# Two units of the third projection between the first loop and the gating's first products

**Profile.** One profiled execution on the slowest core, in us unless ns is written; L12 is line 12 of the kernel. 1 busy time (PEld: TensorE's weight loads), 2 busy tenths in 40 slices (PEclk: granted clock), 3 DMA queues, 4 the chain that ended last, 5 costly groups with the idle time before them and its releaser, 6 DMA issues.

```text
span 1318.1 us, 17180 instructions; the slowest of 8 cores (1305.4 to 1318.1 us)
## 1 busy us (share of the span) xinstructions
PE 1120.4 (85%) x5372; PEld 488.7 (37%) x5372; DVE 508.3 (39%) x759; ACT 633.9 (48%) x960; POOL 133.5 (10%) x126
## 2 busy tenths in 40 slices
PE   3467797667787777777899999999999999999997
PEld 0133343233222222223444444444444444444443
DVE  5788433233554346666334346651110010011002
ACT  5866564353565656666222225787126306504610
POOL 2267542000000000000101000000000000000000
PEclk9889998787997979999999999999999999999999
DMA  8268666971332549314996455566125224314301
GB/s 251 79 105 178 107 132 157 132 158 59 118 121 89 183 131 213 104 64 133 206 142 78 67 80 208 180 220 224 48 96 179 88 85 160 129 64 139 133 16 48
DMA packets 110342, 168.21 MB, mean 128 GB/s; under 512 B 23083, under 2 KB 72461, under 8 KB 108943
## 3 DMA queue, kind: packets, MB, share of 16 engines
q1 hardware_dynamic: 61904, 132.25, 30.2%
q0 software_dynamic: 48352, 34.87, 19.3%
HBM read 157.92 MB, written 54.53 MB: 161 GB/s over the span
## 4 chain that ended last, share of the span: by engine, by line
PE 69%; issue 9%; ACT 8%; DVE 8%; DMA 4%; DVEq 0%; ACTq 0%; SPq 0%
PE ps L858 17%; PE ps L843 16%; DVE arena L1181 6%; PE ps L603 5%; PE ps L806 4%; PE ps L810 4%; DMA dz<-arena 3%; PE ps L821 2%; PE ps L796 2%; PE ps L800 2%; ACT arena L1022 2%; ACT arena L887 2%; PE ps L716 2%; PE ps L717 2%; ACT arena L890 1%
## 5 line engine op out<-in xcount | busy, mean ns | idle before, releaser
L843 PE MATMUL ps<-arena 128*128 128x512 bf16 x1024 | 225.6, 379 | 3.2 <-ACT arena L1131 1.9
L858 PE MATMUL ps<-arena 128*128 128x512 bf16 x1024 | 221.7, 379 | 0.0
L1178 DVE TENSOR_TENSOR arena<-ps,arena 128x1024 bf16<-128x1024 f32 (+1 forms) x128 | 122.4, 957 | 199.6 <-ACT arena L887 102.6
L887 ACT ACTIVATE arena<-ps 128x512 bf16<-128x512 f32 (+1 forms) x208 | 124.1, 597 | 138.4 <-PE ps L806 88.3
L1190 DVE RECIPROCAL stats<-stats 128x1 f32<-128x1 f32 (+2 forms) x58 | 9.3, 161 | 395.2 <-ACT stats L887 395.2
L858 PEld LDWEIGHTS ps<-arena 128*128 128x128 bf16 x1024 | 100.2, 98 | 120.8
L843 PEld LDWEIGHTS ps<-arena 128*128 128x128 bf16 x1024 | 99.3, 98 | 122.3 <-issue 5.5
L890 ACT ACTIVATE tabj<-ps 128x1024 bf16<-128x1024 f32 x32 | 32.8, 1024 | 211.2 <-PE ps L858 198.4
L603 PE MATMUL ps<-arena 128*128 128x512 bf16 x384 | 107.4, 431 | 14.5 <-DVE arena L1181 9.0
L887 ACT ACTIVATE ps<-ps 128x512 f32<-128x512 f32 x128 | 74.7, 583 | 47.8 <-PE ps L843 47.4
L472 POOL TENSOR_TENSOR arena<-arena 128x512 f32<-128x512 f32 x64 | 80.0, 1250 | 72.3 <-ACT arena L887 67.4
(11 more groups left out here) (141 smaller groups left out, 1370.9 us busy)
## 6 DMA issues: line engine op xcount, KB each, us to landing
arena<-wff_bf_scratch SPq DMA_DIRECT2D x64, 512.0 KB, 3.3
arena<-x SPq DMA_DIRECT2D x32, 512.0 KB, 14.1
dk<-arena SPq DMA_DIRECT2D x32, 256.0 KB, 4.4
wff_bf_scratch<-w_ff POOLq DMA_DIRECT2D x16, 512.0 KB, 8.1
arena<-dk SPq DMA_DIRECT2D x32, 256.0 KB, 4.0
dz<-arena SPq DMA_DIRECT2D x32, 256.0 KB, 2.5
arena<-dz SPq DMA_DIRECT2D x32, 256.0 KB, 3.3
bd<-arena SPq DMA_DIRECT2D x32, 256.0 KB, 2.2
```

What stands on the lines that cost most here:

```text
L843: m = pe.matmul(psb(ff1_bank(tb, f)), w1b[n % 3][:, k, (f % 2) * 128:(f % 2) * 128 + 128], hnT[:, k, tb * 512:(tb + 1) * 512], start=(k == ...
L858: m = pe.matmul(psb(2 * s + half), fT[:, f, q * 128:(q + 1) * 128], wff2[:, f, half * 512:(half + 1) * 512], start=(f == 0), stop=(f == 31))
L887: return ac.activation(out=o, in_=in_, func=func, bias=bias, scale=scale)
L1178: return ve.tensor_tensor(out=o, in0=a, in1=b, op=op)
```

**Old kernel.**

| | before |
|---|---|
| time, median of 3 runs | 1326.04 us |
| profiled execution, own time | 1319.62 us |
| its span, slowest core (core 1) | 1318.1 us |
| spans of the eight cores | 1305.4 to 1318.1 us |
| TensorE busy | 1120.4 us, 85% of the span |
| ScalarE busy | 633.9 us, 48% |
| VectorE busy | 508.3 us, 39% |
| chain that ended last, share of TensorE | 69% |
| of ScalarE, of VectorE, issue, DMA | 8%, 8%, 9%, 4% |

**Reference program.**

```python
xn = rmsnorm(h, g_pre_mix)
p = xn @ w_in                     # gating u, v | hyena x1, x2, v | branch gates
p_a, p_b, p_g = split(p)
y_a = spatial_gating(gelu(p_a), ...) @ w_out_a   # 128x128 mixing inside chunks
pc = short_conv(p_b, conv_w, conv_b)             # width 3 along the sequence
x1, x2, v = split(pc)
z = x1 * bidir_fft_conv(v, filter_0, skip_0)
z = x2 * bidir_fft_conv(z, filter_1, skip_1)
y_b = z @ w_out_b
h = h + rmsnorm((sigmoid(g_a) * y_a + sigmoid(g_b) * y_b) @ w_o, g_post_mix)
# then a squared-ReLU MLP of width 4096
```

**Modification.** The diff takes the products, passes, transposes and copies of units 22 and 23 out of the loop on all three engines and puts them at the head of `first_result`. Unit 23 uses the PSUM banks 0 and 1 in place of 5 and 6, so that its products need not wait for unit 22's passes; as these banks hold the loop's filter products, TensorE waits there for the last of their copies (`lp_ke`).

```diff
--- before.py
+++ after.py
@@ -35,7 +35,8 @@
 partner = lambda s: s ^ 1 if s < 14 else s
 ALAG = 5
 
-hy_bank = lambda u: 0 if 4 <= u < 18 and u % 2 == 0 else 5
+
+hy_bank = lambda u: 0 if 4 <= u < 18 and u % 2 == 0 or u == 23 else 5
 
 
 X_AT = [i + 1 if i < 8 else i + 2 for i in range(NT)]
@@ -595,7 +596,7 @@
                 if tg2 == 0:
                     if u % 8 == 0:
                         pe.wait_ge(hy_wb[g], 32)
-                    wait_past(pe, hy_ob, u - 1 if 4 <= u < 18 else u)
+                    wait_past(pe, hy_ob, u - 1 if 4 <= u < 18 or u == 23 else u)
                     if u == 4:
                         pe.wait_ge(f_h, 64)
                 t0 = half * 1024 + tg2 * 512
@@ -694,9 +695,9 @@
                         loop_inverse(0, g - 2)
                     if g < 32:
                         loop_products(0, g)
-                    if g < 24 and g % 4 < 2:
+                    if g < 16 and g % 4 < 2:
                         hy_half(18 + g // 4, g % 4)
-                    if g % 8 in (0, 2) and g < 32:
+                    if g % 8 in (0, 2) and g < 24:
                         hy_trans(16 + 2 * (g // 8) + g % 8 // 2)
 
             def inverse_step_two(m):
@@ -746,6 +747,12 @@
                     gate_trans(2 * j - 3)
 
             def first_result():
+                pe.wait_ge(lp_ke, 32)
+                for u in (22, 23):
+                    hy_half(u, 0)
+                    hy_half(u, 1)
+                hy_trans(22)
+                hy_trans(23)
                 pe.wait_ge(lp_ea, 32)
                 for t in range(4):
                     gate_slot(t)
@@ -1034,9 +1041,9 @@
                         loop_evict_b(0, g - 2)
                     if g < 32:
                         loop_evict_k(0, g)
-                    if g < 24 and g % 4 == 2:
+                    if g < 16 and g % 4 == 2:
                         hy_unit(18 + g // 4)
-                    if g % 8 in (1, 3) and g < 32:
+                    if g % 8 in (1, 3) and g < 24:
                         hy_copy(16 + 2 * (g // 8) + g % 8 // 2)
 
             def gate_in(i):
@@ -1073,6 +1080,10 @@
                     gate_copy(2 * j - 3)
 
             def first_result():
+                hy_unit(22)
+                hy_unit(23)
+                hy_copy(22)
+                hy_copy(23)
                 for t in range(4):
                     gate_slot(t)
                 for n2 in range(18):
@@ -1363,7 +1374,7 @@
                 for g in range(32):
                     if g < 32:
                         loop_product(0, g)
-                    if g < 24 and g % 4 >= 2:
+                    if g < 16 and g % 4 >= 2:
                         hy_unit(18 + g // 4, g % 4 - 2)
 
             def gate_nm(i):
```

**Effect.** Change in run time: +0.76%.

| | before | after |
|---|---|---|
| time, median of 11 runs each | 1324.69 us | 1336.39 us |
| ratio after to before, 95% interval | | 1.0076 (1.0055 to 1.0098) |
| profiled execution, own time / span of its slowest core | 1319.62 / 1318.1 us | 1336.39 / 1334.8 us |
| mean span of the eight cores of that execution | 1313.8 us | 1325.7 us |

The kernel is slower by 0.76%, 10 us by that ratio; the two medians lie 11.7 us apart. The page after, slowest core (core 3): share of busy time, granted clock in 40 slices, the chain's first shares, and groups by line with busy time and mean of one.

A forecast was written before the change was run, and what follows sets the result against it. It took the bound to be a chain of handoffs between TensorE, ScalarE and VectorE, no engine full, ahead of the second loop. Gating 17.2 us later, minus 8.1 (loop) and 1 (loads): 8 us slower, 1334 us, range 1327 to 1340.

The forecast's parts named there:

- The loop loses two units and ends 8.1 us earlier: First loop: eight steps with two units and transposes take 26.7 us, eight bare ones 18.6, so it ends 8.1 earlier.
- The moved products need not wait for the last eviction and take 9.5 us: Turn behind the first loop: the 32 moved products start near 421.5 and take 9.5 us, the first ones slow.
- Nothing hides the drain of unit 23: 4.4 us to the transposes, 4.6 more to the gating: Turn, behind the moved products: passes and edge columns 4.4 us, then transposes and copies 4.6, all exposed before the gating.
- The idle makes the gating's first products slow again: Gating in the turn: over 4 us of idle ahead slows its first products, so nothing comes back there.
- Some 1 us comes back, as the inverse's loads have had more time: Turn, at the inverse: its loads have had more time, so some 1 us may come back.
- The way to a time that isn't slower, that the rest of the turn takes the drain in: Turn: evictions and loads pace its rest, which takes in the drain's 9 us: 1327 us; chances same 0.32, faster 0.06.
- the gating's later start: Turn: the gating starts at 440.0 (421.5 + 9.5 + 4.4 + 4.6), 17.2 us later than before the change.

The follow-up runs named there:

- one experiment: Changed kernel with units 22 and 23 left out of loop and turn: median 1321.8 us, ratio to before 0.9976 (0.9944 to 1.0008), mean span 1309.3 us.

**Why the prediction was right, and which of its terms were off.**

The forecast was 8 us slower, 1334 us, in a range of 1327 to 1340; measured were 10 us (ratio 1.0076), 1336.39 us. The forecast stood on a time before of 1326.04 us, from 3 runs; over 11 runs it is 1324.69. The main cause is the exposed chain of waits behind the moved units: with the same two units' products in the turn but their passes, transposes and copies left out, the kernel took 1318.5 us, 0.4% less than before; with them it takes 0.76% more. The mean spans of the cores are 1310.8 and 1325.2 us, so this chain costs 14.4 us (12.6 in the turn of the profiled executions), and the products 1.5 against a kernel that leaves both units out (1309.3 us; 3.3 in the turn).

- **The loop loses two units and ends 8.1 us earlier**, since eight steps with two units take 26.7 us and eight bare ones 18.6. Right where the units had stood: the twelve steps that lost products or transposes went from 39.0 to 31.0 us on the mean of the cores, and the bare ones kept their 9.3 us for four. The whole loop went from 104.6 to 97.3 us (7.3), as the sixteen steps ahead took 0.8 us more.
- **The moved products need not wait for the last eviction and take 9.5 us.** The start was right, the size too high: 7.9 us on the mean of the cores, from 7.07 where the clock was still up to 9.63 on one core. More important, they were priced as if they were lost in full. Alone in the turn, without their passes, transposes and copies, they lengthened it by 3.3 us (64.5 against 61.2): they start in the wait at the end of the loop, and with no idle between them and the gating the gating's products take 3.5 us in place of 5.2.
- **Nothing hides the drain of unit 23: 4.4 us to the transposes, 4.6 more to the gating.** Right, a little low in its first part, and the term that decides. The trace has 4.9 us from the end of the products to the first transposes and 4.6 from there to the gating. In all, the gating starts 16.0 us later relative to the loop's end (18.1 against 2.1), where 17.2 was forecast.
- **The idle makes the gating's first products slow again.** Right: 5.8 us from gating to inverse (5.6 before), against 3.5 with no idle ahead of it. With 32 idle products in the waits the clock stayed up, the turn was 3.4 us shorter and the mean span 3.9 us; so the clock is about a quarter of the chain's cost (3.4 of 12.6 us in the turn; two standard errors of the 3.9 are 2.1), and the waits and the work in them the rest.
- **Some 1 us comes back, as the inverse's loads have had more time.** Wrong: from gating to second loop the turn takes 59.0 us after and 58.8 before. In the trace before, on core 1, the inverse's first product (at 428.11) follows the gating's last (427.90) without idle, so it did not wait for its load even then, and more time for the load had nothing to give.
- **The way to a time that isn't slower, that the rest of the turn takes the drain in.** It did not happen by itself: that stretch kept its length. It takes an order for it. With the gating's first products ahead of the transposes the kernel took 1328.4 us (ratio 1.0023), and 7.2 of the 16.2 us of the turn were gone.

That the sum came out as near as it did is in part luck, through errors of opposite sign: about 1 us too much for the gating's later start, against 1 us of return that never came and 0.8 us too much for the loop. Together they give 8.9 us in place of 8. The mean spans grew by 9.6 us over all runs, of which loop and turn explain 8.9 in the profiled executions; the rest lies in stretches that scatter more than that, and stays open.

**What to carry to other kernels.**

Work moved out of a woven loop cost in its new place less its busy time than what followed it there. Before moving a unit to a seam, follow its last piece through every engine up to the first instruction that waits for it, and put into that wait what does not depend on it. Products that started on the heels of other products were cheap here, 3.3 us of turn for 32 of them; the same products with their consumers exposed behind them cost 16. And where the time is that of the slowest of eight cores, read stretches on all cores: one experiment was unclear in the time and clear in the mean.

**What the runs showed of the hardware.**

- The granted clock fell where no idle stretch of TensorE shortly before was longer than 1.73 us, and not on every core. After the change, the loop's last step comes behind an idle of 1.73 us on all cores; on core 3 its products already run at a start-to-start of 0.42 us, against 0.22 at the upper level, and the first of the moved ones with them (8.16 us for all 32). So it is on five of the eight cores; on cores 1, 2 and 4 the clock stays up (7.07 us). Behind the 4.9 us of idle that follow, the gating's products are slow on all eight (4.9 to 6.2 us to the inverse against 3.5). With the two units left out, it fell on core 1 in the gating's first products, behind idle stretches of 1.73 and 1.37 us.
- One kernel's loop takes a different time on each core in one execution, in steps of about 3 us (after the change 93.2, 95.5, 98.8 to 99.1 and 102.0 us, at a granted clock of 0.98, 0.95, 0.90 and 0.87), with the same instructions; groups of four steps that take 13.0 us on one core take 14.3 or 15.8 on another, and 10.9 or 14.0 at the place of the last transposes.
- ScalarE's table load ahead of the first Gelu takes 1.28 us (the kernel with the transposes behind the gating's first products, core 6). The Trainium skill, "ScalarE: Activation LUTs", section "What ACT_TABLE_LOAD costs", gives about 1283 ns for the load, which the trace bears out. It adds a drain of about 1380 ns for every switch. This trace shows no such time on either side of the load: the load starts at 423.51, 0.02 us after the copy ahead of it ends, and the Gelu at 424.81, 0.02 us after the load.
